# Hybrid retention and Hyena layer on eight cores: the opening's stages in a new order, one set's head norm and half of the output norms on VectorE

## The chip, the cores and the metric

One Trainium2 chip, eight cores, the same program on each (no core writes to another). Each core has TensorE (PE), VectorE (DVE), ScalarE (ACT), GpSimd (POOL) and the queue of SyncE (SP). The metric is the device time in microseconds of the slowest core. It is measured in several runs; one further execution is profiled, and its records are what is read here.

## The reference

One diffusion layer over 32 prompt sequences of 256 tokens and 4 latent sequences of 1024 tokens, width 1024. The latent tokens are modulated by their conditioning vector, the prompt tokens by a context vector.

```python
h = rmsnorm(x, norm1) * (1 + scale1) + shift1         # shift, scale, gate = silu(c) @ w_ada + b_ada
q, k, v, g, hu, g_ret, g_hy = split(h @ w_in)
o, s_f, s_b = bidir_retention(q, k, v, sigmoid(decay_fwd), sigmoid(decay_bwd), s0_fwd, s0_bwd)
o = head_groupnorm(o)                                 # per head: (o - mean) * rsqrt(var + eps)
y_ret = (silu(g) * o) @ w_ret_o

hv, hx1, hx2 = split(short_conv3(hu, conv_w, conv_b, grid_w))
kers = hyena_filters(L, ...)   # sin MLP of positions, * exp window, / sum over lags of |k|
z = hx1 * long_conv(hv, kers[0], hb[0])               # by FFT
z = hx2 * long_conv(z, kers[1], hb[1])
y_hy = z @ w_hy_o

x = x + gate1 * ((sigmoid(g_ret) * y_ret + sigmoid(g_hy) * y_hy) @ w_out)
h2 = rmsnorm(x, norm2) * (1 + scale2) + shift2
a, b = split(h2 @ w_ffn_in)
x = x + gate2 * ((silu(a) * b) @ w_ffn_out)
```

A last rmsnorm follows, and the retention states of the prompts are outputs too.

## The kernel before

Each core holds 1536 tokens, feature by feature (features on the partitions), as three sets of 512: a and b are the two halves of a latent sequence, c is prompt tokens. All matrix products run set by set, in tiles of 128 output features by 512 tokens, eight matmuls of 128x512 deep. Everything is laid out by hand in one large SBUF array (`arena` in the profile's rows); `sm` is a small array of scalars and `ps` the eight PSUM banks.

The order is one list, `ORDER`, that `stage_order()` writes (lines 127 to 245). Five functions, one for each engine, walk the same list, and each emits its own part of every stage. So each engine has its work in the order of the list, and semaphores with counters (`P`, `A`, `V`, `G` for PE, ACT, DVE, POOL) hold it until the parts that it needs are done. A result in PSUM takes the next bank of a ring given by its stage (`B.take(..., ring=...)`) and waits until the bank's user before it has been emptied. A stage that stands behind others in the list is thus held by theirs, on each engine by another set.

The stages of the opening:
- `z`: the filter MLP over positions (PE L441, L444; DVE L1146 to L1158). `eo` i: block i of 10 of its last product (four matmuls, PE L455), multiplied by the window factors `win` (ACT L887) on DVE (L1176). `decay`: the retention decays, a short chain that goes to and fro between ACT (L875, L877, L879) and DVE (L1162 to L1169).
- `sq` t k: squares of x (ACT L926), added on POOL (L1573, L1576). `rms` t: their sum over features (PE L513) and the inverse root (ACT L932, L935). `hx` t k: x times that root (DVE L1266). `h` t k: times 1 + scale, plus shift, cast to bf16 (ACT L951), for k = 0 to 7.
- `ada` i: a part of the modulation, silu(c) @ w_ada (PE L482, matmuls of 128x2), whose bias is added on DVE (L1218); `mod1` turns scale 1 into 1 + scale times the norm's gain. `load ada` i fetches its weights (POOL queue).
- `hu` t ch: the input projection of the Hyena branch, 12 blocks of 128 channels (PE L523, eight matmuls each for a and for b), copied out by ACT (L960) for a and DVE (L1276) for b; `cv` t ch: the short convolution as three matmuls with diagonal matrices that POOL builds (`diag`; PE L546 to L548; ACT L984); `trp`, `trm`: transposes (PE L555, L556). Block ch of the loop at the end holds hu ch, cv ch - 2, tr ch - 3 and the side work `side[ch]`.
- the side work: `mx` f o n, for a filter's lag, the larger of the absolute values of two halves (ACT L914 or DVE L1187, then DVE L1191); `norm`, their sum over positions by matmul (PE L463); `sums` f o, from it the factors, through ACT's copy of the row (L894), a PE product that turns it (L470) and a chain on DVE (L1197 to L1213); `kd`, the filters' spectra (PE L502, L505, L506), of which the short filters of set c come first and the long ones (s) in blocks 6 to 10.

Behind the opening follow the long convolutions, projections of q, k, v and gates, retention, output, merge and FFN. The retention's output of chunk c: `o` t c (PE L758), its statistics on DVE (`rstd`), `on` t c, the normalised copy from PSUM (ACT L1092, four 128x128 pieces), `got` t c, the transpose back (PE L772). `output_order(t)` has them in pairs of chunks (0, 1) and (2, 3).

The banks and the two wait lines that matter:

```python
ps = B.take("hu", t, ch, ring=ALL if t == "c" else (6, 7) if t == "a" and ch < 2 else early(ch))
ps = B.take("ada", i, ring=LOW)
# early(ch): banks 0 to 5 while ch < 4, all eight from then on
```

## Time and profile before

| | us |
|---|---|
| three runs | 986.75, 989.01 (median), 1069.49 |
| the profiled execution | 985.5 |
| its spans, cores 0 to 7 | 978.1, 981.8, 983.9, 977.8, 979.5, 983.3, 984.0, 977.1 |
| core 6: PE busy | 893.9 (91%) |
| core 6: DVE, ACT, POOL busy | 457.5 (46%), 379.2 (39%), 148.4 (15%) |

The span is the time from a core's first instruction to its last; the profiled execution's own time lies 1.5 us above the longest. The profile's page is of core 6, and all rows below are of core 6 unless they say otherwise. Of the groups of instructions on the page the costliest are the FFN's first product (L829, 228.9 us on PE) and its second (L840, 114.5); the projections of the Hyena branch (L523) are 79.4 us with 20.2 us of idle time in front of them. The page's slices of the granted TensorE clock are at 9 tenths or more but for two of the first sixth of the span (7 and 8 tenths) and the last (8). A busy PE is a pipelined one: 16 matmuls of 128x512 back to back show as one row whose time runs from the first one's start to the last one's end.

### The profile page before, as it was taken

The page shows a single profiled execution, that of the slowest core. Times are in us where ns is not written, and L with a number is a line of the kernel's source. Part 1 is how long each engine was busy: PE and PEld are TensorE (multiplying, and loading weights), DVE is VectorE, ACT ScalarE, POOL GpSimd, SP SyncE. Part 2 cuts the span into 40 slices and gives each one's busy share as a digit, 9 for nine tenths or more (in the row PEclk, how much of TensorE's full clock was granted, in tenths as well). Part 3 has the DMA queues.
Part 4 walks back from the last instruction along what each step waited for, and adds up shares of the span by engine and source line. Part 5 has one row for each costly group of instructions (what it writes and reads, how often), then busy time and mean ns, then how long its engine had stood idle before and what let it go on. Part 6 is the DMA issues. An engine that isn't in the chain of part 4 may idle for free.

```text
span 984.0 us, 14461 instructions; the slowest of 8 cores (977.1 to 984.0 us)
## 1 busy us (share of the span) xinstructions
PE 893.9 (91%) x4722; PEld 414.4 (42%) x4722; DVE 457.5 (46%) x890; ACT 379.2 (39%) x636; POOL 148.4 (15%) x248
## 2 busy tenths in 40 slices
PE   3755979999998999888998989999999999999994
PEld 0211444444554545544543434444444444444442
DVE  4694443646556526745776644531222222322224
ACT  3536234456462436545357352431113111231111
POOL 4526327213334200100000201100000000000000
PEclk9999789999999999999999999999999999999998
DMA  9979921232467860591232499999110002100022
GB/s 176 199 99 159 173 75 66 69 136 28 60 86 108 119 97 22 108 151 43 87 129 65 84 188 159 211 157 164 34 54 11 22 33 75 33 11 33 34 85 96
DMA packets 76914, 91.98 MB, mean 93 GB/s; under 512 B 3016, under 2 KB 54920, under 8 KB 76586
## 3 DMA queue, kind: packets, MB, share of 16 engines
q0 software_dynamic: 50032, 45.88, 34.1%
q1 hardware_dynamic: 26810, 45.18, 14.7%
q8 instruction: 41, 0.67, 0.3%
q14 instruction: 31, 0.25, 0.1%
HBM read 121.19 MB, written 15.73 MB: 139 GB/s over the span
## 4 chain that ended last, share of the span: by engine, by line
PE 81%; DVE 6%; DMA 5%; ACT 4%; issue 3%; SPq 0%; POOL 0%; DVEq 0%; ACTq 0%; POOLq 0%
PE ps L829 23%; PE ps L840 12%; PE ps L523 8%; PE ps L783 7%; PE ps L670 5%; PE ps L810 4%; DMA arena<-xT 4%; PE ps L502 3%; PE ps L799 3%; PE ps L592 3%; PE ps L663 2%; PE ps L620 1%; PE ps L607 1%; ACT arena L1092 1%; DMA x1s<-arena 1%
## 5 line engine op out<-in xcount | busy, mean ns | idle before, releaser
L829 PE MATMUL ps<-arena 128*128 128x512 bf16 x1056 | 228.9, 379 | 0.0
L829 PEld LDWEIGHTS ps<-arena 128*128 128x128 bf16 x1056 | 103.4, 98 | 125.6 <-issue 1.7
L1521 DVE TENSOR_TENSOR arena<-ps,arena 128x512 bf16<-128x512 f32 x66 | 45.6, 691 | 163.7 <-PE ps L829 159.6
L840 PE MATMUL ps<-arena 128*128 128x512 bf16 x528 | 114.5, 379 | 0.0
L523 PE MATMUL ps<-arena 128*128 128x512 bf16 x288 | 79.4, 424 | 20.2 <-DVE sm L1218 14.3
L783 PE MATMUL ps<-arena 128*128 128x512 bf16 x384 | 91.4, 393 | 4.6 <-ACT arena L1104 4.6
L1124 ACT ACTIVATE arena<-ps 128x512 f32<-128x512 f32 x66 | 39.2, 595 | 143.9 <-PE ps L829 143.7
L1497 DVE SCALAR_TENSOR_TENSOR arena<-ps,sm,arena 128x512 f32<-128x512 f32 x48 | 35.9, 750 | 96.9 <-PE ps L840 82.9
L840 PEld LDWEIGHTS ps<-arena 128*128 128x128 bf16 x528 | 51.6, 98 | 62.3
L1113 ACT ACTIVATE arena<-arena 128x512 f32<-128x512 f32 x48 | 30.2, 630 | 118.2 <-DVE arena L1497 99.1
L670 PE MATMUL ps<-arena 128*128 128x512 bf16 x288 | 65.8, 379 | 0.0
L783 PEld LDWEIGHTS ps<-arena 128*128 128x128 bf16 x384 | 38.1, 101 | 51.8 <-issue 11.8
L523 PEld LDWEIGHTS ps<-arena 128*128 128x128 bf16 x288 | 29.5, 105 | 63.8 <-issue 39.6
L1470 DVE SCALAR_TENSOR_TENSOR arena<-arena,ps 128x512 f32<-128x512 f32 x48 | 32.2, 685 | 38.2 <-PE ps L799 30.1
L858 ACT ACT_TABLE_LOAD x32 | 41.1, 1283 | 22.3 <-DVE arena L1497 20.2
L799 PE MATMUL ps<-arena 128*128 128x512 bf16 x192 | 45.4, 379 | 0.0
L1104 ACT ACTIVATE arena<-ps 128x512 f32<-128x512 f32 x48 | 27.8, 594 | 39.2 <-PE ps L783 39.0
L810 PE MATMUL ps<-arena 128*128 128x512 bf16 x192 | 42.1, 379 | 0.2 <-DVE arena L1477 0.2
L670 PEld LDWEIGHTS ps<-arena 128*128 128x128 bf16 x288 | 27.4, 98 | 29.5
L1678 POOL DMA_DIRECT2D arena<-w_f x12 | 10.5, 908 | 187.2 <-DVE arena L1462 134.9
L455 PE MATMUL ps<-arena 128*128 128x512 bf16 x40 | 22.3, 593 | 17.5 <-DVE sm L1218 8.1
L984 ACT ACTIVATE arena<-ps,sm 128x512 bf16<-128x512 f32 x36 | 25.9, 746 | 25.8 <-PE ps L548 18.8
(223 smaller groups left out, 1203.8 us busy)
## 6 DMA issues: line engine op xcount, KB each, us to landing
arena<-w_in POOLq DMA_DIRECT2D x11, 1024.0 KB, 21.7
arena<-w_f POOLq DMA_DIRECT2D x10, 1024.0 KB, 31.9
arena<-w_ada POOLq DMA_DIRECT2D x16, 512.0 KB, 8.6
arena<-xT SPq DMA_DIRECT2D x3, 2048.0 KB, 22.0
arena<-xT SPq DMA_DIRECT2D x24, 256.0 KB, 5.0
x1s<-arena SPq DMA_DIRECT2D x24, 256.0 KB, 8.4
arena<-x1s SPq DMA_DIRECT2D x24, 256.0 KB, 2.7
yT<-arena SPq DMA_DIRECT2D x24, 256.0 KB, 2.1
```

The lines of the kernel that those rows point to most:

```text
L523: ins = pe.matmul(ps, lhsT=WHU[:, k, ch * 128:(ch + 1) * 128], rhs=HT[t][:, k, :], start=k == 0, stop=k == 7)
L670: ins = pe.matmul(ps, lhsT=w[:, k, h * 128:(h + 1) * 128], rhs=HT[t][:, k, :], start=k == 0, stop=k == 7)
L783: ins = pe.matmul(ps, lhsT=w[oc // 4][:, k, oc % 4 * 128:(oc % 4 + 1) * 128], rhs=HT[t][:, k, :], start=k == 0, stop=k == 7)
L799: ins = pe.matmul(ps, lhsT=w[:, k, oc * 128:(oc + 1) * 128], rhs=src[:, k, :], start=k == 0, stop=k == 3)
L810: ins = pe.matmul(ps, lhsT=WO[:, k, oc * 128:(oc + 1) * 128], rhs=MIXT[:, k, :], start=k == 0, stop=k == 7)
L829: ins = pe.matmul(ps, lhsT=w[cb][:, k, c:c + 128], rhs=HT[t][:, k, :], start=k == 0, stop=k == 7)
L840: ins = pe.matmul(ps, lhsT=WF2[k][:, oc * 128:(oc + 1) * 128], rhs=UT[:, k, :], start=k == 0, stop=k == 21)
L858: act.preload_act_table_set(name)
L1124: act.activation(out=SA[ch % 2], in_=B["fa", t, ch], func=AF.Silu).then_inc(A.sem, 1); A("fa", t, ch)
L1470: v.scalar_tensor_tensor(out=tg, in0=tg, scalar=1.0, in1=B["y", t, oc, i], op0=ALU.add, op1=ALU.mult).then_inc(V.sem, 1); V("m", t, oc, i)
L1497: v.scalar_tensor_tensor(out=out, in0=B[stage, t, oc], scalar=g, in1=old, op0=ALU.mult, op1=ALU.add).then_inc(V.sem, 1); V(what, t, oc)
L1521: v.tensor_tensor(out=UT[:, ch, :], in0=B["fb", t, ch], in1=SA[ch % 2], op=ALU.mult).then_inc(V.sem, 1); V("ut", t, ch)
```

## The change

In words, beside the code below:
- `decay` goes from behind filter block 5 to behind block 2; the squares of x b from blocks 3, 4 to 3, 5; `rms` a, `hx` a, `rms` b each one block or so earlier, and `hx` b is split: four of eight stand in blocks 8 and 9.
- `ada` 0 to 3 and `mod1` stand together behind block 9.
- `h` b is made on DVE (a new function, one tensor_scalar of 128x512 each), in turn with `h` a on ACT.
- The lag maxima and norms come in portions of two lags, one in each of blocks 0 to 5, with eight reused buffers; the sums of c in block 1, `ada` 4 and 5 in block 2, 6 and 7 in block 4, 8 and 9 in block 5; `ada` 10 and 11 join the list that is spread over the prompt set's projections.
- Weight loads: the second quarter of the Hyena input weights (`whu` 1) goes from the start to behind the loads of `ada` 4 and 5; `ada` 6, 7 and `whu` 2 stand behind hu a 0. On SP's queue the small MLP weights go ahead of the constants.
- `early(ch)` (banks 0 to 5) holds to ch 5 and now serves hu a 0 and 1, the transposes and the spectra of c too; `ada` 0 to 3 use banks 6 and 7.
- `on` of chunks 1 and 3 is made on DVE, by four tensor_scalar of 128x128 from PSUM.

The core of the diff:

```diff
+        if i == 2:
+            o += [("decay",)]
+        if i in (3, 5):
+            o += [("sq", "b", k) for k in range(2 * i - 6, 2 * i - 2)]
+        if i == 4:
+            o += [("rms", "a")]
...
+    o += [("ada", 0), ("ada", 1), ("mod1",), ("hx", "b", 4), ("ada", 2), ("ada", 3), ("load", "ada", 4), ("load", "ada", 5), ("load", "whu", 1)]
+    o += [("hx", "b", k) for k in range(5, 8)]
     for k in range(8):
-        o += [("h", "a", k), ("hx", "b", k)]
-    o += [("hu", "a", 0)] + [("load", "ada", i) for i in range(4, 8)] + [("load", "whu", 2)] + [("diag", ch) for ch in range(2)]
-    o += [("h", "b", k) for k in range(8)]
+        o += [("h", "a", k), ("h", "b", k)]
+    o += [("hu", "a", 0), ("load", "ada", 6), ("load", "ada", 7), ("load", "whu", 2)] + [("diag", ch) for ch in range(2)]
     o += [("hu", "b", 0), ("hu", "a", 1), ("hu", "b", 1)]
-    side = {0: [("mx", f, o, n) for f, n in terms[:4] for o in range(2)],
-            1: [("mx", f, o, n) for f, n in terms[4:8] for o in range(2)] + [("ada", 4), ("load", "ada", 8), ("ada", 5), ("load", "ada", 9)],
...
+    def mx(j):
+        return [("mx", f, o, n) for f, n in LAGS[2 * j:2 * j + 2] for o in range(2)]
+    def norms(j):
+        return [("norm", f, o, n) for f, n in LAGS[2 * j:2 * j + 2] for o in range(2)]
+    side = {0: mx(0), 1: norms(0) + mx(1) + [("sums", "c", 0), ("sums", "c", 1)], 2: [("ada", 4), ("load", "ada", 8), ("ada", 5), ("load", "ada", 9)] + norms(1) + mx(2),
+            3: norms(2) + mx(3), 4: [("ada", 6), ("ada", 7)] + norms(3) + mx(4) + [("kd", 0, "c", 0), ("kd", 1, "c", 0)] + [("sq", "c", k) for k in range(4)],
+            5: norms(4) + [("sums", "s", 0), ("sums", "s", 1), ("ada", 8), ("ada", 9)] + [("sq", "c", k) for k in range(4, 8)], 6: [("rms", "c")],
...
-        return (0, 1, 2, 3, 4, 5) if ch < 4 else ALL
+        return (0, 1, 2, 3, 4, 5) if ch < 6 else ALL
...
-            ps = B.take("hu", t, ch, ring=ALL if t == "c" else (6, 7) if t == "a" and ch < 2 else early(ch))
+            ps = B.take("hu", t, ch, ring=ALL if t == "c" else early(ch))
...
+        def h(t, k):
+            if t != "b":
+                return
+            if k == 0:
+                v.wait_ge(V.sem, V["ada", 3])
+            v.wait_ge(V.sem, V["hx", t, k])
+            v.tensor_scalar(out=HT[t][:, k, :], in0=XT[t][:, k, :], scalar1=A1[:, k, 1:2], scalar2=colm[:, k, 1:2], op0=ALU.mult, op1=ALU.add).then_inc(V.sem, 1); V("h", t, k)
...
+        def on(t, c):
+            if c % 2 == 0:
+                return
+            v.wait_ge(V.sem, V["nmr", t, c // 2])
+            if c >= 2:
+                v.wait_ge(P.sem, P["got", t, c - 2])
+            for h4 in range(4):
+                ins = v.tensor_scalar(out=ON[1][:, h4, :], in0=B["o", t, c][:, h4 * 128:(h4 + 1) * 128], scalar1=RST[:, 4 + h4:5 + h4], scalar2=NMR[:, 4 + h4:5 + h4], op0=ALU.mult, op1=ALU.add)
+            ins.then_inc(V.sem, 1); V("on", t, c)
+            B.emptied("dve", "o", t, c)
```

What stands where, as the program has it. The line numbers of the changed kernel are 2 higher on PE and ACT than before, and 2 to 14 higher on DVE.

PE before, from the middle of the filter blocks to the first convolution: the modulation `ada` 0, 1 stood further up, 2 and 3 (64 matmuls of 128x2) ahead of the first four projections, and `ada` 4, 5 (32 of them) between these and those of block 2.

```order
L455 MATMUL ps<-arena 128x512 x12
L513 MATMUL ps<-arena 128x512
L455 MATMUL ps<-arena 128x512 x4
L482 MATMUL ps<-arena 128x2 x64
L523 MATMUL ps<-arena 128x512 x32
L482 MATMUL ps<-arena 128x2 x32
L523 MATMUL ps<-arena 128x512 x16
L546 MATMUL ps<-arena 128x512
```

PE after the change, the same place:

```order
L457 MATMUL ps<-arena 128x512 x12
L515 MATMUL ps<-arena 128x512
L457 MATMUL ps<-arena 128x512 x8
L484 MATMUL ps<-arena 128x2 x128
L525 MATMUL ps<-arena 128x512 x32
L465 MATMUL ps<-arena 1x512 x4
L472 MATMUL ps<-arena 128x1 x8
L525 MATMUL ps<-arena 128x512 x16
L548 MATMUL ps<-arena 128x512
```

`ada` 4, 5 went from ahead of block 2 to behind its convolutions; four norms (L465) and the turned row of the sums of c (L472) stand in their place.

ACT before, the windows (L887), squares (L926) and the decay's three (L875, L877, L879):

```order
L887 ACTIVATE arena<-arena,sm 128x512
L926 ACTIVATE arena<-arena 128x512 x4
L887 ACTIVATE arena<-arena,sm 128x512 x2
L926 ACTIVATE arena<-arena 128x512 x4
L887 ACTIVATE arena<-arena,sm 128x512
L926 ACTIVATE arena<-arena 128x512 x4
L887 ACTIVATE arena<-arena,sm 128x512
L875 ACTIVATE sm<-sm 128x8
L877 ACTIVATE sm<-sm,arena 128x8
L879 ACTIVATE sm<-sm 128x24
```

ACT after:

```order
L889 ACTIVATE arena<-arena,sm 128x512
L928 ACTIVATE arena<-arena 128x512 x4
L889 ACTIVATE arena<-arena,sm 128x512
L877 ACTIVATE sm<-sm 128x8
L879 ACTIVATE sm<-sm,arena 128x8
L881 ACTIVATE sm<-sm 128x24
L889 ACTIVATE arena<-arena,sm 128x512
L928 ACTIVATE arena<-arena 128x512 x4
L889 ACTIVATE arena<-arena,sm 128x512
L934 ACTIVATE arena<-ps,sm 128x512
```

The decay's three went ahead of both groups of squares of x b (the last two of four in each list).

DVE before, from the last filter blocks to the first maxima (L1187, L1191):

```order
L1176 TENSOR_TENSOR arena<-ps,arena 128x512 x8
L1218 TENSOR_TENSOR sm<-ps,sm 128x8 x2
L1266 TENSOR_TENSOR arena<-arena 128x512 x8
L1276 CAST arena<-ps 128x8x64 x2
L1187 TENSOR_SCALAR arena<-arena 128x1024
L1191 TENSOR_TENSOR arena<-arena 128x512 x2
```

DVE after:

```order
L1178 TENSOR_TENSOR arena<-ps,arena 128x512 x4
L1272 TENSOR_TENSOR arena<-arena 128x512 x2
L1222 TENSOR_TENSOR sm<-ps,sm 128x8 x2
L1228 TENSOR_SCALAR sm<-sm 128x16
L1230 TENSOR_TENSOR sm<-sm 128x16
L1272 TENSOR_TENSOR arena<-arena 128x512
L1222 TENSOR_TENSOR sm<-ps,sm 128x8 x2
L1272 TENSOR_TENSOR arena<-arena 128x512 x3
L1280 TENSOR_SCALAR arena<-arena,sm 128x512 x8
L1290 CAST arena<-ps 128x8x64 x2
L1189 TENSOR_SCALAR arena<-arena 128x1024
L1195 TENSOR_TENSOR arena<-arena 128x512 x2
```

The modulation's additions stand together, five of the eight scalings of x b lie ahead of the last two of them, and eight new operations (L1280) ahead of the first evacuation (L1290).

## Rows read from the trace of the kernel before

**Rows 1.** Windows: start:end, length, busy PE, PEld, DVE, ACT, POOL, PEclk, DMA share, GB/s.
```profile
0.00:150.00 150.00, 98.86 (x549) 37.76 (x550) 82.53 (x176) 65.73 (x100) 63.71 (x93) 0.92 0.85 148
150.00:250.00 100.00, 100.00 (x523) 45.95 (x522) 54.84 (x88) 53.14 (x94) 34.28 (x84) 1.00 0.28 74
```

**Rows 2.** Waits of PE: waiting line <- releaser: total us, times, longest.
```profile
PE ps L523 <- DVE sm L1218: 14.3, 2, 10.0
PE ps L772 <- ACT arena L1092: 10.4, 7, 3.1
...
PE ps L758 <- ACT arena L1092: 1.6, 1, 1.6
...
PE ps L470 <- ACT arena L894: 1.3, 2, 0.7
```

**Rows 3.** Timeline of PE: start, length, instruction, count, [idle before <- releaser].
```profile
71.14 5.52 PE L523 MATMUL ps<-arena 128*128 128x512 bf16 x8 [1.33 <-ACT arena L951]
78.20 10.78 PE L523 MATMUL ps<-arena 128*128 128x512 bf16 x24 [1.53 <-ACT arena L951]
...
99.74 5.86 PE L523 MATMUL ps<-arena 128*128 128x512 bf16 x16 [9.99 <-DVE sm L1218]
...
113.88 5.62 PE L523 MATMUL ps<-arena 128*128 128x512 bf16 x16
...
130.88 5.65 PE L523 MATMUL ps<-arena 128*128 128x512 bf16 x16 [4.27 <-DVE sm L1218]
...
149.06 3.61 PE L523 MATMUL ps<-arena 128*128 128x512 bf16 x16
152.51 2.75 PE L502 MATMUL ps<-arena 128*128 128x512 bf16 x12
```

**Rows 4.** Timeline of ACT in the opening.
```profile
36.71 1.32 ACT L887 ACTIVATE arena<-arena,sm 128x512 f32<-128x512 f32 x2
42.49 2.19 ACT L926 ACTIVATE arena<-arena 128x512 f32<-128x512 f32 x4 [4.47 <-DMA arena<-xT]
...
48.51 0.71 ACT L887 ACTIVATE arena<-arena,sm 128x512 f32<-128x512 f32 x1
...
70.18 5.75 ACT L951 ACTIVATE arena<-arena,sm 128x512 bf16<-128x512 f32 x8 [3.93 <-DVE sm L1218]
```

**Rows 5.** Timeline of DVE in the opening.
```profile
18.63 0.43 DVE L1149 TENSOR_SCALAR arena<-arena 128x512 f32<-128x512 f32 x1
...
28.42 8.46 DVE L1176 TENSOR_TENSOR arena<-ps,arena 128x512 bf16<-128x512 f32 x14 [0.17 <-PE ps L455]
...
49.80 0.91 DVE L1162 TENSOR_SCALAR sm<-sm 128x8 f32<-128x8 f32 x1 [7.35 <-ACT sm L877]
50.82 2.70 DVE L1165 TENSOR_SCALAR sm<-sm 128x4 f32<-128x4 f32 x4
...
54.24 0.23 DVE L1218 TENSOR_TENSOR sm<-ps,sm 128x8 f32<-128x8 f32 x2
...
57.43 2.48 DVE L1266 TENSOR_TENSOR arena<-arena 128x512 f32<-128x512 f32 x4
...
90.20 0.76 DVE L1191 TENSOR_TENSOR arena<-arena 128x512 bf16<-128x512 bf16 x2
```

**Rows 6.** Windows of 2 us, columns as in rows 1.
```profile
94.00:96.00 2.00, 0.00 (x0) 0.00 (x0) 1.90 (x6) 1.71 (x3) 2.00 (x3) 0.52 1.06 244
...
104.00:106.00 2.00, 2.00 (x10) 0.89 (x9) 0.30 (x1) 0.00 (x0) 0.00 (x0) 0.92 1.06 206
```

**Rows 7.** The load of the third weight quarter, issue to landing.
```profile
DMA to landing us min/median/max: 31.3/31.3/31.3
```

**Rows 8.** Timeline of PE at the retention's output.
```profile
427.63 0.38 PE L772 MATMUL ps<-arena 128*128 128x128 bf16 x4 [1.01 <-ACT arena L1092]
```

**Rows 9.** The spectra's matmuls on core 6 and core 5: duration ns, first and last start.
```profile
L502 PE MATMUL ps<-arena x136: 376/379/390, 139.0 to 208.6; 128*128 128x512 bf16 x136
L502 PE MATMUL ps<-arena x136: 376/379/390, 134.5 to 204.2; 128*128 128x512 bf16 x136
```

## The prediction before the result

> **What bounds the kernel now.** I read the cores first, then the page's busy times, then windows along core 6, the slowest and the one on the page. TensorE (PE) is busy 91% of the span. The windows say where it is not: of the first 150 us it works 98.9, of the next 100 all [rows 1]. So the opening idles 51 us, and later only pieces of a microsecond or three are to be had. The waits of PE name the causes [rows 2]: projections waiting for DVE's modulation adds (14.3 us in two waits), the transposes of the retention output waiting for ScalarE's (ACT's) normalisation (10.4 in seven), the filter chain waiting for ACT's copy of a row (1.3). PE's timeline places them [rows 3]: 9.99 us ahead of the projections of block 2, 4.27 ahead of block 4. Both times the release is an addition of `ada` whose matmuls were long done: on DVE it stands behind the maxima of eight filter lags (from 90.20 [rows 5] to PE's release at 99.74: 1.2 us each). PE's order puts `ada` 4, 5 ahead of hu a 2, and hu a 2 waits for the bank that the addition empties.
>
> A second loss sits behind those waits. Within the hole the granted clock falls to 0.52 of full, and it is back at 0.92 only from 104 [rows 6]: the lower of the two levels, 1.2 GHz, outlasts the hole by 4 us and more. The 16 projection matmuls of blocks 2, 3 and 4 take 5.86, 5.62 and 5.65 us; the same 16 at the upper level take 3.61 [rows 3].
>
> **The change, part by part.** Sums are against the profiled execution, 985.5 us.
>
> *Decay and the filter blocks.* DVE waits 7.35 us until 49.80 for ACT's logarithm [rows 5], which stands behind ACT's squares of x b, themselves 4.47 late for x [rows 4]. In the new order the logarithm follows the fourth window (36.71 plus one of 0.66) and DVE gets it at 38.0, as the row 48.51 to 49.80 shows the distance (1.29). The decay block then takes 4.4 as before (49.80 to 54.24, where the next stage begins): 42.4. Behind it remain 28 filter evacuations of 0.60 (8.46 for 14), 13 scalings `hx` of 0.62 (2.48 for 4) before `ada` 3, and about 2.0 for the modulation adds and waits between them: 42.4 + 16.8 + 8.1 + 2.0 = 69.3. ACT starts `h` a at 69.4; before, 70.18 [rows 4]. So only 0.8 us: removing the stall exposes DVE's own queue, not a gain of 7. The squares of x b are behind x's landing at 42.5 but are not needed until block 7. Small filter weights first: nothing, since the third weight, which the first DVE work waits for, keeps its place.
>
> *Head norms on two engines.* Before, ACT makes `h` a (8 in 5.75 us, 70.18), then `h` b; PE takes hu a 0 at ACT's pace (5.52 from 71.14), waits 1.53, and takes the next 24 matmuls in 10.78, the first eight again at ACT's pace [rows 3]. Done 88.98. After, DVE makes `h` b beside ACT. The trace has no tensor_scalar of this form on DVE; the nearest is 0.43 for 128x512 f32 (18.63), and the most stretched row is that of the four tiny ones at 50.82, 2.70 together, 0.5 each above the two at 54.24 [rows 5]. Bounds 0.43 and 0.93 each: the eight take 3.4 to 7.4 us from 71.2, and hu b 0 needs its eighth at about 78.9. Hidden at both. PE then runs hu a 0 from 70.4 to 75.9 and 24 matmuls without wait: 5.4 us at the upper level, 8.8 at the lower (5.86 for 16). I take 7.4, since PE comes out of a thinly filled stretch: 83.3. **Gain 5.7**, bounds 4.3 and 7.7.
>
> GpSimd (POOL) now issues six loads and twelve diagonal builds around these DVE operations. The Trainium skill, page "SBUF — State Buffer", section "Who interferes with whom", says that a tensor_scalar in a two-port mode and GpSimd shut each other out of a shared port for a whole instruction. By it the eight would cost up to the stretched price above, and the sum would stay as it is; the row at 50.82, beside GpSimd adds, agrees in kind.
>
> *Side work spread over blocks 0 to 5.* Removed: 14.3 + 1.3 of waits, and about 0.4 in small ones: 16.0. Removed with them the low clock: 2.25 + 2.01 + 2.04 over 3.61 in three blocks, and an estimate of 1.4 for some 30 other matmuls in the same stretches: 7.7. Together 23.7. Added: the row sums of the c filters now stand behind block 1. DVE copies hu b 1 out by 84.0 (its cast), does two lags at 1.2, PE's four norms follow, ACT copies the row behind its absolute values, about 88.3, and PE needs 1.9 us for the chain: hu a 2 at 90.2. That is 6.9 behind 83.3, in it 2.8 of PE work that before lay elsewhere: 4.1. One block runs at the lower clock behind it: 2.2. `ada` 4 waits for a block that ACT's convolution copy frees, 0.4; kd c on fewer banks, 0.3; the sums of the s filters stand on ACT behind four squares of x c (2.19 for four, as those of x b [rows 4]), 2.1 with the turn. Added 9.1. **Net 14.6.** The first long-filter spectrum, at 152.51 now, comes at about 132.
>
> *Loads.* whu 1, the second quarter of the input weights, is issued by POOL behind `ada` 3 and two loads, about 72 instead of in the opening. Its sister, behind four adaLN loads, took 31.3 us to land [rows 7]; it is now behind two, so it lands at 103 at the latest and, with fewer ahead, near 90. Block 4 needs it about 105.9 (90.2 and two blocks of projections, convolution and side work, 7.8 each). Covered, by 3 us at the worst bound; beyond that it costs one for one. `ada` 10 and 11 (0.5 us each) move to the late list, beside full PE: nothing gained.
>
> *Retention output.* Two of each four chunks' normalisations go from ACT to DVE. The second transpose of a pair waited 1.01 us (427.63) [rows 8], in sets a and b alike; one output matmul waited 1.6 [rows 2]. **Gain 3.5** (2 x 1.01 and 1.5). The first of each pair keeps its wait (up to 3.1), since it hangs on the shared statistics. Bounds 1 and 6.
>
> *Which core is last.* Core 5 reaches the kd stage at 134.5, core 6 at 139.0 [rows 9], but they end at 983.3 and 984.0: from there core 5 needs 848.8, core 6 845.0. The openings differ by when x lands, which the new order takes off the path, so they converge, and up to 3.8 of core 6's gain is not seen. I take 2.0.
>
> Sum: 985.5 - 5.7 - 14.6 - 3.5 + 2.0 = 963.7. The two runs that lie together, 986.75 and 989.01, have a mean 2.4 above the profiled one: 966.1, so **966**.
>
> **The rivals.**
> *Half given back.* New short waits in blocks 1 to 5 (bank turns on six banks, ACT's queue) or a clock that sinks in more of them: against 9.1 allowed for, 19. Time 970 to 979. For it: five engines share one order and each of the spread pieces has its own chain over three engines; DVE and ACT are not full there (82.5 and 65.7 of 150 [rows 1]), which speaks against more.
> *The hole only moves.* The path through blocks 0 to 5 is set by a filter chain of fixed length, from lag maxima over norms and sums to the spectra. Then 14.6 is not gained; time about 981. Against it: the chain's work on DVE is 12 us for ten lags, in an opening with 67 idle on DVE.
> *Better.* New holes nearly none, clock high throughout: 6 to 10 more, 956 to 960.
> *Slower.* One long hole becomes many short ones, and the clock stays at its lower level from block 2 on. That costs 2.25 per 16 matmuls, 0.62 of their upper-level time. The whole gain, 22, is gone when 35 us of upper-level PE work run low, about up to 150 us; low through some 55 us of it, into the spectra, it is 1000. For it: the three slow blocks (99.74, 113.88, 130.88 [rows 3]), each behind a hole by under 20 us. Against: PE was at full clock through 150 to 250 [rows 1]. The Trainium skill, page "TensorE: Matmul & The Clock Gate", section "HAM oscillation — how this bites in real kernels", tells of kernels whose short recurring waits start each tile cold; the three slow blocks fit that so far, and by it the time would be this rival's.
>
> **How the numbers follow.** As forecast (960 to 969.5) 0.52; better (below 960) 0.08; half given back (969.5 to 979) 0.29; hole moves (979 to 987) 0.08; slower 0.03. The range 957 to 979 leaves out 0.02 + 0.11 and a little of the edges, 0.8 inside; the likeliest case's own is 960 to 969.5. A measurement here can tell 2% from no change, 969.2: faster 0.60, same 0.37, slower 0.03.
>
> **What would show it.** Logarithm at DVE by 38, `h` a at 69 to 70 on ACT, no PE wait between the eight of hu a 0 and hu b 1, which ends by 84; a hole of 5 to 8 us before hu a 2 released by ACT's row copy, and no wait above 2 us from there; first s spectrum at 130 to 134; the waits for L1218 gone; granted clock low at most once behind the hole; the second transposes of each pair without wait. I am wrong if a load of `w_in` or `w_ada` releases PE, if `h` b holds PE, if waits of blocks 2 to 5 sum over 8 us, or if the first s spectrum comes after 138.

## The result, and the profile after

| | before | changed |
|---|---|---|
| median of runs, us | 989.01 | 981.31 (980.51 to 983.45, five runs) |
| ratio | 1 | 0.9946, 95% interval 0.9924 to 0.9968 |
| spans in the profiled execution | 977.1 to 984.0 | 970.2 to 981.9 |

The change made the kernel about 5 us faster, 0.5% by the ratio; the forecast was 966, in a range from 957 to 979. The page's first line and the waits of PE on core 6, the slowest again (waiting line <- releaser: total us, times, longest); the line numbers are those of the changed kernel:

```profile
span 981.9 us, 14397 instructions; the slowest of 8 cores (970.2 to 981.9 us)
```
```profile
PE ps L457 <- DVE arena L1178: 17.0, 9, 8.2
...
PE ps L774 <- ACT arena L1094: 7.0, 4, 2.8
PE ps L484 <- DVE sm L1222: 6.0, 1, 6.0
...
PE ps L504 <- DVE sm L1222: 2.7, 1, 2.7
PE ps L465 <- DVE arena L1195: 2.2, 2, 1.9
...
PE ps L609 <- ACT arena L1039: 1.8, 1, 1.8
...
PE ps L472 <- ACT arena L896: 1.6, 2, 0.9
```

The 14.3 us for `ada`'s additions [rows 2] are gone from the projections, and the transposes wait 7.0 instead of 10.4. In the filter blocks (L457) PE waits 17.0 us for DVE, and 6.0 more for it ahead of `ada` (L484). Before, the filter blocks waited 13.3 us for DVE, in the same view of the kernel before (a further 3.8 is the same in both kernels):

```profile
PE ps L455 <- DVE sm L1218: 8.1, 1, 8.1
PE ps L455 <- DVE arena L1176: 5.2, 5, 2.5
```

A new line is the wait of the inverse transform (L609). PE's timeline in the opening (start, length, instruction, count, [idle before <- releaser]) says when the waits come, beside [rows 3]:

```profile
75.53 1.85 PE L484 MATMUL ps<-arena 128*128 128x2 bf16 x64 [6.03 <-DVE sm L1222]
79.41 10.69 PE L525 MATMUL ps<-arena 128*128 128x512 bf16 x31 [2.03 <-ACT arena L953]
92.04 0.92 PE L465 MATMUL ps<-arena 128*1 128x512 bf16 x2 [1.95 <-DVE arena L1195]
...
95.19 3.54 PE L472 MATMUL ps<-arena 1*128 1x1 f32 x16 [0.93 <-ACT arena L896]
...
126.41 5.30 PE L525 MATMUL ps<-arena 128*128 128x512 bf16 x16 [1.04 <-DVE arena L1256]
...
146.00 4.39 PE L504 MATMUL ps<-arena 128*128 128x512 bf16 x12 [2.71 <-DVE sm L1222]
```

The first projection starts at 79.41 instead of 71.14, the first long-filter spectrum at 146.00 instead of 152.51. So on this core the opening lost 8 us and won 15 back; 1.9 of the 8 are not the change's, as DVE's first filter evacuation starts at 27.04 here and at 25.13 in the kernel before. The timelines of ACT and of DVE show the loss, beside [rows 4, 5]; first ACT's:

```profile
39.23 0.19 ACT L877 ACTIVATE sm<-sm 128x8 f32<-128x8 f32 x1
...
68.80 0.69 ACT L934 ACTIVATE arena<-ps,sm 128x512 f32<-128x512 f32 x1 [3.29 <-PE ps L484]
...
77.74 5.75 ACT L953 ACTIVATE arena<-arena,sm 128x512 bf16<-128x512 f32 x8 [7.54 <-DVE sm L1222]
```

And DVE's:

```profile
39.92 0.91 DVE L1164 TENSOR_SCALAR sm<-sm 128x8 f32<-128x8 f32 x1 [3.52 <-ACT sm L879]
...
52.20 5.21 DVE L1272 TENSOR_TENSOR arena<-arena 128x512 f32<-128x512 f32 x4
...
70.31 1.29 DVE L1272 TENSOR_TENSOR arena<-arena 128x512 f32<-128x512 f32 x2 [3.22 <-ACT arena L937]
...
79.37 5.57 DVE L1280 TENSOR_SCALAR arena<-arena,sm 128x512 bf16<-128x512 f32 x8
```

The decay did move (39.92 instead of 49.80, that is 12.88 us behind the first filter evacuation; the forecast, 38.0, was 12.87 behind it). Behind it DVE takes 5.21 us for four scalings of x a (2.48 before) and later waits 3.22 us for the root of x b, which ACT starts only at 68.80, released by the matmuls of `ada` 0. The sum over features that the root needs (L515) had ended at 62.0.

Since the first loads land at different times on different cores, single cores mislead. The experiments are read by four stretches, each the mean over the eight cores, from the first and last starts of lines: from the first filter evacuation on DVE to the first `h` a on ACT; from there to the last spectrum matmul; to the last projection hu c; to the last transpose of the output.

| kernel | to h a, us | to spectra's end | to last hu c | to output's end | median us | ratio to before (95%) |
|---|---|---|---|---|---|---|
| before | 43.8 | 137.1 | 89.4 | 252.0 | 989.0 | 1 |
| changed | 50.7 | 125.2 | 94.0 | 248.5 | 981.3 | 0.9946 (0.9924 to 0.9968) |
| e15, changed again | 51.0 | 125.2 | 94.0 | 248.2 | 981.8 | 0.9954 (0.9939 to 0.9968) |
| e1 | 47.2 | 124.3 | 94.7 | 248.0 | 980.7 | 0.9931 (0.9905 to 0.9958) |
| e2 | 50.7 | 125.6 | 93.6 | 248.8 | 982.1 | 0.9933 (0.9916 to 0.9951) |
| e3 | 51.3 | 125.1 | 94.5 | 248.7 | 984.4 | 0.9958 (0.9942 to 0.9973) |
| e4 | 46.6 | 124.7 | 94.2 | 248.3 | 979.0 | 0.9914 (0.9890 to 0.9937) |
| e8 | 44.4 | 125.2 | 94.1 | 248.2 | 974.3 | 0.9891 (0.9862 to 0.9919) |
| e5 | 50.7 | 125.2 | 93.3 | 246.4 | 976.9 | 0.9926 (0.9901 to 0.9951) |
| e6 | 50.7 | 130.8 | 92.3 | 246.1 | 982.8 | 0.9976 (0.9966 to 0.9986) |
| e7 | 50.7 | 124.9 | 94.2 | 252.2 | 992.8 | 1.0002 (0.9989 to 1.0015) |
| e14 | 44.4 | 124.9 | 92.9 | 248.6 | 989.6 | 0.9888 (0.9846 to 0.9930) |
| e9 | 44.4 | 124.9 | 87.8 | 245.1 | 966.2 | 0.9804 (0.9787 to 0.9820) |
| e10 | 44.6 | 126.4 | 94.0 | 248.2 | 975.7 | 0.9903 (0.9882 to 0.9924) |
| e11 | 44.6 | 129.6 | 95.5 | 249.0 | 980.5 | 0.9950 (0.9933 to 0.9968) |
| e12, before with one part | 43.9 | 137.2 | 89.6 | 248.1 | 979.1 | 0.9942 (0.9928 to 0.9957) |
| e13 | 44.6 | 122.2 | 87.8 | 245.3 | 964.4 | 0.9768 (0.9743 to 0.9794) |

Some executions are slower at a lower clock, whatever the kernel: the ratio compares each kernel with the one before on the same chip without them, while the medians take them in (992.8 for e7, 989.6 for e14). The change in the four stretches: +6.9, -11.9, +4.6, -3.5, together -3.9, against a forecast of about -0.8, -19.5, 0, -3.5, together -23.8.

### The profile page after: what moved, and what is told of

It reads as the page before. It is cut to its first block, busy times and chain, and to the rows that moved or that the text cites. A ratio compares the mean times of both kernels' runs of the same rounds, so it can differ in the third digit from the quotient of the medians.

```text
span 981.9 us, 14397 instructions; the slowest of 8 cores (970.2 to 981.9 us)
## 1 busy us (share of the span) xinstructions
PE 885.1 (90%) x4634; PEld 415.6 (42%) x4722; DVE 476.5 (49%) x922; ACT 365.1 (37%) x604; POOL 149.8 (15%) x248
## 4 chain that ended last, share of the span: by engine, by line
PE 81%; DVE 7%; ACT 4%; issue 4%; DMA 2%; POOL 1%; DVEq 0%; ACTq 0%; POOLq 0%; SPq 0%
PE ps L831 23%; PE ps L842 12%; PE ps L785 7%; PE ps L525 6%; PE ps L672 6%; PE ps L812 4%; PE ps L504 3%; PE ps L801 3%; PE ps L594 2%; PE ps L665 2%; PE ps L609 1%; PE ps L622 1%; DMA arena<-pw 1%; DMA x1s<-arena 1%; DVE arena L1178 1%
## 5 line engine op out<-in xcount | busy, mean ns | idle before, releaser
L831 PE MATMUL ps<-arena 128*128 128x512 bf16 x1035 | 227.6, 379 | 1.1
L831 PEld LDWEIGHTS ps<-arena 128*128 128x128 bf16 x1056 | 103.3, 98 | 125.6 <-issue 1.7
L842 PE MATMUL ps<-arena 128*128 128x512 bf16 x517 | 113.9, 379 | 0.6
L785 PE MATMUL ps<-arena 128*128 128x512 bf16 x375 | 90.1, 392 | 5.5 <-ACT arena L1106 5.1
L525 PE MATMUL ps<-arena 128*128 128x512 bf16 x275 | 70.3, 403 | 7.8 <-ACT arena L953 2.0
L672 PE MATMUL ps<-arena 128*128 128x512 bf16 x278 | 66.3, 387 | 0.5
L801 PE MATMUL ps<-arena 128*128 128x512 bf16 x186 | 44.4, 379 | 0.3
L812 PE MATMUL ps<-arena 128*128 128x512 bf16 x188 | 41.7, 379 | 0.4 <-DVE arena L1503 0.2
L457 PE MATMUL ps<-arena 128*128 128x512 bf16 x39 | 20.2, 568 | 21.0 <-DVE arena L1178 17.0
L986 ACT ACTIVATE arena<-ps,sm 128x512 bf16<-128x512 f32 x36 | 25.9, 746 | 27.6 <-PE ps L550 19.5
```

The costliest lines, as they stand in the source:

```text
L525: ins = pe.matmul(ps, lhsT=WHU[:, k, ch * 128:(ch + 1) * 128], rhs=HT[t][:, k, :], start=k == 0, stop=k == 7)
L672: ins = pe.matmul(ps, lhsT=w[:, k, h * 128:(h + 1) * 128], rhs=HT[t][:, k, :], start=k == 0, stop=k == 7)
L785: ins = pe.matmul(ps, lhsT=w[oc // 4][:, k, oc % 4 * 128:(oc % 4 + 1) * 128], rhs=HT[t][:, k, :], start=k == 0, stop=k == 7)
L801: ins = pe.matmul(ps, lhsT=w[:, k, oc * 128:(oc + 1) * 128], rhs=src[:, k, :], start=k == 0, stop=k == 3)
L812: ins = pe.matmul(ps, lhsT=WO[:, k, oc * 128:(oc + 1) * 128], rhs=MIXT[:, k, :], start=k == 0, stop=k == 7)
L831: ins = pe.matmul(ps, lhsT=w[cb][:, k, c:c + 128], rhs=HT[t][:, k, :], start=k == 0, stop=k == 7)
```

## Experiments: the opening up to the first head norm

**e1.** In ACT's `rms`, both kernels have a line that the change left alone: for t == "b" ACT waits for PE's `ada` 0, as the root's buffer lies on the weights of `ada` 0. The edit brings these matmuls forward:

```diff
+        if i == 5:
+            o += [("ada", 0), ("ada", 1), ("mod1",)]
         if i == 7:
             o += [("rms", "b")]
...
-    o += [("ada", 0), ("ada", 1), ("mod1",), ("hx", "b", 4), ("ada", 2)
+    o += [("hx", "b", 4), ("ada", 2)
```

> The changed kernel with the stages ada 0, ada 1 and mod1 put back to behind filter block 5; all else as changed. Theory A (ACT's root of x b may not write before PE has done ada 0, because the root's buffer lies on ada 0's weights, and ada 0 now stands behind the last filter block): DVE's 3.2 us of waiting for that root goes, the distance from the first filter evacuation on DVE to the first h a on ACT falls from 51.4 to about 48.3 us on every core, and the time falls by 2 to 3, from 981.3 to about 978.5. Rival B (DVE's own queue sets the start of h a, and the wait only fills a gap that it would have anyway): distance 51 to 51.4, time unchanged.

The wait is gone and the first stretch is 47.2 instead of 50.7, so theory A holds for the place of the loss and rival B falls. The time fell less than the stretch: 0.9931 lies inside the interval of the changed kernel's own ratio, so the runs alone do not show this gain.

**e2.** The edit puts SP's load of `cst` first again.

> The changed kernel with SP's queue as before: the constants first, then the positions and the MLP weights. Theory A (the first filter work on DVE waits for the third MLP weight, whose place in its queue is the same, and its landing differs by core, 23.4 to 26.9 us for the first filter evacuation in the changed kernel, 24.2 to 26.0 before): the mean of the first evacuation over the eight cores stays within 0.5 of 25.0, the time stays within 1 of 981.3. Rival B (the constants' later landing, 10.3 instead of 3.4, holds the opening): the mean comes 1.5 to 2 earlier and the time with it, about 979.5.

Stretches and time are those of the changed kernel. The mean first evacuation on DVE is at 24.8 us, in the changed kernel at 25.7 and in its repetition e15 at 25.3; before, with the same queue as e2, at 25.6. On core 6 the constants land at about 10.2 us in the changed kernel and at 3.3 before, yet the first evacuation hardly moves. This part is worth nothing that can be told from noise here, as forecast.

**e3 and e4.** The scalings of x a one block later, `if i in (6, 7)` instead of `(5, 6)`; e3 in the changed kernel, e4 in e1's.

> The changed kernel with the scalings hx a back behind filter blocks 6 and 7, so that GpSimd's additions of x b's squares are over or nearly over when they run. Theory A (two operands in the same memory ports: the four scalings beside GpSimd's additions take 5.2 us instead of 2.5): four rows of hx a in 2.5 to 3.0 us, distance from the first filter evacuation to the first h a 48.5 to 49, time down by 2 to 2.7 to about 979. Rival B (the long rows are a matter of place in the queue, the time is lost elsewhere if they are short): rows short, distance 51, time unchanged.

> Both edits together: ada 0, 1 and mod1 behind filter block 5, and hx a behind blocks 6 and 7. Theory A (two separate costs on the same chain): distance 45.5 to 46 us from the first filter evacuation to the first h a, about 6 less than 51.4, time 975 to 976. Rival B (both sit in front of one other limit, such as PE's filter blocks or the root of x b): no more than the larger of the two alone, 978 to 979.

Both expectations missed: e3's stretch is 51.3 where theory A had 48.5 to 49, e4's is 46.6 where it had 45.5 to 46, and e4's 979.0 us is the rival's time. In e3 the four rows took longer still: on core 2 they run from 53.21 and GpSimd's last four additions from 52.44. DVE's row and POOL's, each from its engine's timeline of e3:

```profile
53.21 6.06 DVE L1272 TENSOR_TENSOR arena<-arena 128x512 f32<-128x512 f32 x4
```
```profile
52.44 6.28 POOL L1602 TENSOR_TENSOR arena<-arena 128x512 f32<-128x512 f32 x4 [0.90 <-ACT arena L928]
```

One block was not far enough to part them, so e3 said nothing on the cause. The same holds for e4, where the four rows take 5.33 on that core; it gave 0.6 beyond e1.

**e8.** The kernel of e1, with the squares of x b early and all eight scalings of x a behind the additions (two edits at once):

```diff
-        if i in (3, 5):
-            o += [("sq", "b", k) for k in range(2 * i - 6, 2 * i - 2)]
+        if i in (3, 4):
+            o += [("sq", "b", k) for k in range(4 * i - 12, 4 * i - 8)]
...
-        if i in (5, 6):
-            o += [("hx", "a", k) for k in range(4 * i - 20, 4 * i - 16)]
+        if i == 7:
+            o += [("hx", "a", k) for k in range(8)]
```

> The changed kernel with ada 0, 1 and mod1 behind filter block 5, the squares of x b behind blocks 3 and 4, and all eight hx a behind block 7, when GpSimd's additions are done. Hx a behind blocks 6 and 7 alone did not take them out of the additions' way (the four rows took 5.3 to 6.1 us). Theory A (DVE and GpSimd share the memory ports): all hx a rows 0.62 each, the distance from the first filter evacuation on DVE to the first h a falls from 47.1 (ada 0, 1 moved alone) to 44 to 44.5, the time to about 977. Rival B (the long rows come from reading x fresh from its landing, or from the loads in flight): the rows are long at the new place too, distance 46 to 47.

Theory A holds. DVE's timeline of e8 (core 3), where GpSimd's additions run from 49.95 to 58.3:

```profile
57.85 5.23 DVE L1274 TENSOR_TENSOR arena<-arena 128x512 f32<-128x512 f32 x8
```

Eight take 5.23, the first of them still stretched (the longest of the line is 1016 ns, the median 679); in e1 on the same core the first four took 5.23 and the other four 2.49. The stretch is 44.4, 2.8 under e1, and the ratio 0.9891. So of the 6.9 us lost, 3.5 were the hold on the root and 2.8 went with the stretched scalings, and 0.6 are left. The changed kernel's trace says the same over all eight cores: each of the 32 scalings that run beside a GpSimd addition takes 1.70 us (median), the other 96 of the opening take 0.68. On the same contention the Trainium skill, page "SBUF — State Buffer", section "Who interferes with whom", says that a DVE instruction with two operands in SBUF contends with a GpSimd instruction that reads SBUF. These rows agree: 1.3 us from one start to the next beside the additions (5.21 for four), 0.62 without.

## Experiments: behind the spectra

**e5.** PSUM banks are dealt by rings, each with its own turn. By the program's own deal, `inv1` 0 takes bank 2 in the changed kernel, which `cv` c 0, the stage in front of it, has just filled; before it took bank 0, long empty. The shift comes from the wider use of the six-bank ring.

```diff
         def hu(t, ch):
+            if (t, ch) == ("c", 0):
+                B.turn[ALL] += 2
```

> The changed kernel with one line more: the turn of the ring of all eight PSUM banks is moved on by two ahead of hu c 0, nothing else. In the changed kernel the first inverse-transform tile inv1 0 takes the very bank that cv c 0, the stage right before it, has just filled; before, that bank was long empty. The stretch from the last spectrum matmul to the last projection hu c took 93.7 to 95.4 us in the changed kernel, 89.1 to 90.5 before. Theory A (the turn of the banks costs it): waits of PE for ACT and DVE in that stretch fall from about 7 to 3 us, the stretch to 90 to 91.5, time about 978. Rival B (ada 10 and 11 and their loads and additions, now in that stretch, cost it): stretch 93.5 or more, time as 981.3.

The wait that theory A named went, but the stretch fell only to 93.3, which is next to rival B's 93.5. Other waits took its place, in the waits of PE on core 3 from 205 to 305 us:

```profile
PE ps L484 <- DMA arena<-w_ada: 3.7, 1, 3.7
PE ps L596 <- DVE sm L1224: 3.0, 2, 2.1
```

The second line is the forward transform of the second convolution, waiting for banks that the additions of `ada` stages empty: by the deal, two of its tiles take the banks of `ada` 11 and of `ada` 14. The first line lies outside the stretch. The last hu c matmul starts at 294.12, and the wait is that of the last of the late `ada` stages, in PE's timeline of e5 on core 3 (its first row is `ada` 10):

```profile
240.67 0.54 PE L484 MATMUL ps<-arena 128*128 128x2 bf16 x16 [0.99 <-DVE arena L1331]
...
299.96 0.54 PE L484 MATMUL ps<-arena 128*128 128x2 bf16 x16 [3.73 <-DMA arena<-w_ada]
```

The weights of `ada` 10 were there at 239.6 (issued at 230.23, 9.3 us to landing); PE waited for a bank that DVE (L1331) emptied. e5's ratio is still 2 us better than the changed kernel's, and that comes from the next stretch, 246.4 instead of 248.5.

**e6.** `ada` 10 and 11 and their loads in blocks 4 and 5 again.

> The changed kernel with ada 10, 11 and their loads back in blocks 4 and 5 and the late list from 12 on as before. Theory A (bank turns): from the last spectrum matmul to the last hu c 92.5 to 94.5 us instead of 93.7 to 95.4, since only the two stages' own 0.5 us each leave it; the waits of inv1 0 stay. Rival B (the longer late list): 89 to 90.5 as before, and the time 3 to 4 lower, but for what blocks 4 and 5 lose.

The stretch behind the spectra is 92.3, next to theory A's range (92.5 to 94.5) and far from the rival's, and the wait of the inverse transform for ACT stays. But the stretch up to the spectra's end grew by 5.6 us. These two stages cost much more in blocks 4 and 5 than their matmuls. Against that stand 1.7 us less behind the spectra and 2.4 less up to the output's end, so by the stretches the move to the late list, which I priced at nothing, gave 1.5 net, and by the ratios 2 to 3.

**e9 and e14.** In e8's kernel both edits of the late stretch (e9), then the second alone (e14). The second edit puts six empty places ahead of `ada` 10; since the list is spread evenly over the prompt set's projections, all ten of its `ada` stages move, and with them the banks that they take:

```diff
-    late = [("load", "ada", i) for i in (10, 11, 12)]
+    late = [("load", "ada", i) for i in (10, 11, 12)] + 6 * [("pause",)]
```

> The kernel with ada 0, 1 up, squares up and hx a behind block 7 (974.3 us), and in it the ring of eight banks moved on by two ahead of hu c 0 as well as six empty places ahead of ada 10 in the late list, so that its weights have time to land (with the banks alone PE waited 3.7 us for them and 3.0 for additions). Theory A (two causes in this stretch, bank turns and the landing of ada 10's weights, each hidden behind the other): the stretch from the last spectrum matmul to the last hu c falls from 94.1 to 89.5 to 90.5 us, the time by 3.5 to about 971. Rival B (a third limit, the additions on DVE or ACT's tables): stretch 92.5 or more, time 973 to 974.

> The kernel with the three edits of the opening (974.3 us) and of the two edits of the late stretch only the six empty places ahead of ada 10; the ring's turn stays. Theory A (bank turns and landing are two causes; the ring's turn alone took 0.7 us off the stretch from the last spectrum matmul to the last hu c, both together 6.3): inv1 0 still takes the bank that cv c 0 has just filled, its wait of 1.8 us stays, the stretch is 91 to 93. Rival B (the place of ada 10 alone sets it, the turn is harmless): 88 to 89.

e9 gives 87.8 us, below theory A's range and below even the 89.4 of before, and a ratio of 0.9804. e14 gives 92.9, in theory A's range. The bank turn alone gave 0.7 (e5, in the changed kernel), the later list alone 1.2 (e14), both together 6.3, so each loss is hidden behind the other. Of the ratio's step from e8 to e9, 8.6 us, another 3.1 lie in the next stretch (245.1 instead of 248.2), as in e5. The waits of PE in that stretch, 195 to 305 us, of e14 on core 3:

```profile
PE ps L486 <- DMA arena<-w_ada: 1.9, 1, 1.9
PE ps L611 <- ACT arena L1041: 1.7, 1, 1.7
PE ps L538 <- DVE arena L1331: 1.6, 1, 1.6
```

And of e9 on core 6:

```profile
PE ps L486 <- DMA arena<-w_ada: 1.8, 1, 1.8
PE ps L598 <- DVE arena L1337: 1.3, 1, 1.3
```

The bank waits (L611, L538) went with the turn. What the second edit removed is a bank wait too, and not the landing of `ada` 10's weights that I expected: these had landed before PE took `ada` 10 in every one of these kernels (e8 on core 3: landed at 233.0, taken at 237.8), and the waits for `w_ada` above belong to the fifth (e14) and the last (e9) of the late stages. In the changed kernel the inverse transform's tile right behind `ada` 10 takes the bank of `ada` 10, and PE waits for its addition, in the waits of core 6 from 195 to 305 us:

```profile
PE ps L609 <- DVE sm L1222: 1.2, 1, 1.2
```

In e9, on that core, no wait for an addition (L1226) is left in the stretch. No run moved the landing without the banks, so that the landing cost nothing is read from these rows, not from an experiment.

## Experiments: blocks of projections, head norm, output

**e10.** In e8's kernel `ada` 8 and 9 ahead of the last norms and the sums of the s filters.

> The same base (974.3 us) with ada 8 and 9 ahead of the last norms and the sums of the s filters in block 5. Theory A (PE waits 2.7 us at the first long spectrum for the bank that ada's addition empties, which stands on DVE behind the chain of the sums, and starts it at the lower clock level): that wait goes, the first 12 matmuls of the spectra take 2.8 instead of 4.3 us, the stretch from the first h a to the last spectrum matmul falls from 125.2 to about 121.5, time about 970.5. Rival B (the chain of the sums itself is what the spectrum waits for, the addition only marks it; or the weights of ada 8, 9 are not there yet): wait of 1.5 us or more under another name, stretch 124 or more.

Rival B holds. The 2.7 us wait ahead of the spectra went, others came or grew (2.2 instead of 1.3 for the chain of the sums, L1203, and 1.1 ahead of `ada`), and the stretch is 126.4, not 121.5.

**e11.** In e8's kernel the head norm `h` b on ACT, behind hu a 0.

> The same base (974.3 us) with h b on ACT again, behind hu a 0, as before. Theory A (the head norm on two engines is worth the wait and ACT's pace that it removed): from the first h a to the end of hu b 1 18.5 us instead of 12.5, and 4 to 6 us of it arrive at the last spectrum matmul (129 to 131 instead of 125.2), time 978 to 980. Rival B (DVE's lag maxima then start earlier, and the gap ahead of hu a 2 takes up what comes late): stretch to the last spectrum matmul under 128, time within 2 of 974.3.

Theory A holds. PE's timeline on core 3, e8 and then e11:

```profile
72.08 11.51 PE L527 MATMUL ps<-arena 128*128 128x512 bf16 x32 [4.19 <-ACT arena L955]
```
```profile
72.01 5.52 PE L527 MATMUL ps<-arena 128*128 128x512 bf16 x8 [4.39 <-ACT arena L953]
79.06 10.00 PE L527 MATMUL ps<-arena 128*128 128x512 bf16 x24 [1.53 <-ACT arena L953]
```

The 32 matmuls end at 83.6 with two engines and at 89.1 with one, 5.5 us; 4.4 arrive at the spectra's end, and the ratio is 0.9950 against 0.9891.

**e13.** In e9's kernel the norms and sums of the c filters from block 1 to block 2:

```diff
-    side = {0: mx(0), 1: norms(0) + mx(1) + [("sums", "c", 0), ("sums", "c", 1)], 2: [("ada", 4)
+    side = {0: mx(0), 1: mx(1), 2: norms(0) + [("sums", "c", 0), ("sums", "c", 1)] + [("ada", 4)
```

> The kernel with the three edits of the opening and both of the late stretch (966.2 us), and in it the norms and the sums of the c filters moved from block 1 to block 2, behind its projections. Theory A (the gap ahead of hu a 2 comes from where that chain stands: norms that wait for lag maxima, a row that ACT copies, and PE's turning of it at the lower clock level): PE goes from hu b 1 to hu a 2 with at most 1 us between, the stretch from the first h a to the last spectrum matmul falls from 124.9 to 119 to 122, the time to 961 to 963. Rival B (the chain is as long behind hu 2, and holds block 3 instead, or ada 4's bank does): a wait of 4 us or more at block 2's or 3's side work, stretch 124 or more, time as 966.2.

The stretch is 122.2 instead of 124.9, just outside theory A's 119 to 122, and the time 964.4 instead of its 961 to 963. The gap is gone: 48 projection matmuls stand in one row (the trace has 47 of them), and a smaller wait appears where the rival had one of 4 us or more. PE's timeline on core 6:

```profile
72.47 14.46 PE L529 MATMUL ps<-arena 128*128 128x512 bf16 x47 [5.04 <-ACT arena L957]
90.22 1.91 PE L474 MATMUL ps<-arena 1*128 1x1 f32 x16 [1.02 <-ACT arena L900]
94.50 0.57 PE L486 MATMUL ps<-arena 128*128 128x2 bf16 x16 [1.89 <-DVE sm L1205]
```

This is the fastest kernel of the study: 964.39 us, 0.9768 (0.9743 to 0.9794). Its interval overlaps that of e9, so the last 2.7 us rest on the stretch and not on the time. It is also the only one whose interval lies wholly more than 2% below the kernel before.

**e7 and e12.** The output's normalisation all on ACT in the changed kernel; and the reverse, the split alone in the kernel before.

> The changed kernel with the retention output's normalisation of all chunks on ACT again. Theory A (the split is worth what the removed waits said): from the last hu c to the last transpose of the output 252 us as before instead of 248.5, time 3.5 higher, near 985; PE's waits for ACT's normalisation back at 10 us in 7. Rival B (PE is held there by the statistics and the stretch only changes because it comes at another phase): 248 to 249.5, time unchanged.

> The kernel before with nothing but the retention output's normalisation of odd chunks on DVE. Theory A (the part is worth 3.5 us wherever it is put): from the last hu c to the last transpose of the output 248.5 us instead of 252.0, time 3.5 below the kernel before. Rival B (it helps only behind the new opening): 251 to 252, time unchanged.

Theory A holds both times for the stretch: without the split 252.2 against 248.5, with it 248.1 against 252.0, so 3.7 and 3.9 us. The runs moved by more, 5.5 and 5.7 us by the ratios, and no stretch says where the rest lies. The split alone gives 0.9942, the whole change 0.9946: all other parts together brought this version nothing.

**e15.** The changed kernel once more.

> The changed kernel unaltered, on the same chip as its variants: what differs between chips and runs. Theory A (its parts cost and give what the stretches say on every core): stretches as before, 50.7, 125.2, 94.0 and 248.5 us, time 979 to 983. Rival B (they depend on how the loads land on a chip): a stretch off by more than 1.5.

Theory A holds; the stretches repeat within 0.3.

## Why the prediction was wrong, point by point

- *Decay and the filter blocks* (start of `h` a 0.8 earlier): this step failed. The stretch grew by 6.9. The logarithm came where I put it, seen from the first filter evacuation, and DVE took 17.2 us for the 28 evacuations (4.87, 2.48, 2.47, 4.87, 2.48) against 16.8. The terms missed were the root of x b, held on ACT by `ada` 0 (3.5, e1), and the scalings priced at 0.62 from a row with no GpSimd beside them (2.8, e8). I followed the order of each engine, but not a wait that the diff leaves alone and whose releaser the diff moves: one line of `rms`, and the order showed `ada` 0 going behind ten filter blocks.
- *Head norms on two engines* (5.7, of it 0.8 for the earlier start, so 4.9 behind the first `h` a): right, and a little more. Eight rows of DVE take 5.57 us, 0.70 each, between the bounds 0.43 and 0.93, and they are hidden. From the first `h` a to the end of hu b 1 core 6 needs 12.4 us (77.74 to 90.10) instead of 18.8, 6.4 less; e11 gives 5.5 at the same place, and 4.4 of it at the spectra's end.
- *Side work* (14.6): the mechanism was right, the size was not. First `h` a to spectra's end fell by 11.9 with the head norms in it, against 19.5. Missed: 2.1 in the gap ahead of hu a 2 (8.96 between 90.10 and 99.06; both filters' rows are turned, x16 in 3.54, where I had 1.9 at the upper level), waits for banks in blocks 4 and 5 (1.0, 1.3, 2.7), and two more stretches at the lower clock level (5.30 and 4.39 in the rows at 126.41 and 146.00, against 3.61 and 2.75 [rows 3], 3.3). My list had 2.8 us for all waits behind block 2, and these three are 5.0. So 2.1, 2.2 and 3.3 are 7.6 on core 6; less the 1.5 that the head norms gave beyond the forecast, that is 6.1 of the 7.1 that this core's stretch missed.
- *Loads*: whu 1 was covered: it landed at 101.2, the projections of block 4 start at 114.69, and no load of `w_in` releases PE. But `ada` 10 and 11 beside a full PE, with nothing gained or lost, was the second failed step. Behind the spectra the change lost 4.6, by the turn of the ring and by the places and banks of the late `ada` stages (e5, e9, e14), while leaving blocks 4 and 5 gained 5.6 (e6). The waits of PE in that stretch were 3.6 us before, 7.0 in the changed kernel and 2.3 in e9 (means of the eight cores).
- *Retention output* (3.5): right, 3.5 in the change's own stretch, 3.7 in e7 and 3.9 in e12.
- *Which core is last* (2.0 lost): not settled. In the two profiled executions the mean of the spans fell by 4.4 (980.7 to 976.2) and the longest by 2.1 (984.0 to 981.9), which would fit; by the runs' ratio the slowest core fell by 5.3, more than the mean.
- The sum of the misses: 7.7 at the start, 7.6 in the blocks and 4.6 behind are 19.9 of stretches (3.9 against 23.8). Less the 2.0 taken for the last core, and less 1.4 by which the runs fell more (5.3 by the ratio) than the stretches, that is 16.5; 981.31 against the forecast 966 is 15.3. Of the rivals "half given back" and "the hole only moves" (979 to 987) are nearest. The first ended at 979 and had the loss in blocks 1 to 5 alone. The second has the time, but not the reason: the stretch behind the first `h` a did fall by 11.9, 7.0 more than the 4.9 forecast for the head norms alone, and the losses of 6.9 and 4.6 lie ahead of that stretch and behind it, so a time in its range is no support for it. The slower rival came only in part: the mean granted clock of the first 150 us is 0.85 instead of 0.92 [rows 1], but from 150 to 250 us it is 1.00 in both. Of my signs of being wrong one came: the first long-filter spectrum started later than 138, at 146.00.

What stays open: the exact share of each bank wait in blocks 4 and 5, since e10 only exchanged them; why e6's two stages cost 5.6 there, as their landing and their banks were not parted; and why the ring's turn also shortens the stretch up to the output's end by 2 to 3 us.

## What to carry to other kernels

When a stage moves, search every wait on that stage, also in code that the diff doesn't touch: a buffer shared with the moved stage's input turns its new place into a hold on another engine. Price a VectorE operation with two operands in SBUF by what GpSimd does beside it at the new time, not by a row from another time. And where PSUM banks are dealt in turn, print the deal of both versions: a moved stage shifts all later ones, and a bank that was free by luck may now be the one just filled. A stage of 16 tiny matmuls takes a bank like any other, and whoever gets that bank next waits for its addition.

## What was not expected of the hardware

The granted clock in the profile does not tell all low stretches. In the kernel before, from 84 to 86 us the window shows it at 1.00, while 6 matmuls of 128x512 fill these 2 us, 0.33 us each; the 16 of [rows 3] at 149.06 take 0.23 each, and those at 113.88, at the lower level, 0.35. The windows of the kernel before, columns as in [rows 1]:

```profile
84.00:86.00 2.00, 2.00 (x6) 0.67 (x5) 0.58 (x1) 0.00 (x0) 1.26 (x5) 1.00 1.32 164
```

The same stage also ran at either level in kernels with the same order: the projections of block 5 took 5.30 us in the changed kernel (126.41) and in e8 (119.95), 3.61 in e9 (118.10). The next block was the other way round, 5.13 in e9 (129.04) and 1.89 for each half in e8 (131.77, 134.96). So 1.7 us of a single core's block can come from the clock alone.
